# One root for two norms at the block seams, an earlier embedding split, and queries ahead of the context

## What was changed

Three things are done. (1) At the two seams between blocks the sum of the squares of the normed x is formed as the sum of squares of the old x with each tile weighted by (gain squared + EPS), so that the next block's norm needs one root, with EPS squared in place of EPS; the gains of both norms are multiplied once at the start (the second seam's at its place). x itself is normed in place later, under the next block's projections. (2) p is loaded and split at the start of the second block's MLP, and the embedding's first two tiles are multiplied ahead of the norm's sum. (3) The third block norms x first, projects queries, then keys, then the context's part, in a new weight order.

```diff
     w = ("w_in_3", 0, 0)
+    plan.append((("c_q",), DT, [(*w, 2048, 256)]))
+    plan.append((("c_q2",), DT, [(*w, 2304, 128)]))
     plan.append((("c_kv",), DT, [(*w, 2432, 256)]))
     plan.append((("c_kr",), DT, [(*w, 2688, QK_ROPE)]))
...
+TWO_NORMS = {"b2": 0, "c": 1}
+def two_norms_vector(K, ve):
+    for which, gain in enumerate(("final", "g_final_2")):
+        f, factor = K.column(gain, 0, DT), K.two[:, which, 0, :]
+        ve.e.tensor_tensor(factor, f, f, MUL).then_inc(*K.inc("vector_step"))
+        ve.wait_ge(*K.so_far("vector_step"))
+        ve.e.tensor_scalar(factor, factor, EPS, None, ADD).then_inc(*K.inc("vector_step"))
+    ve.e.tensor_tensor(K.two[:, 0, 1, :], K.column("final", 0, DT), K.column("g_mix_2", 0, DT), MUL).then_inc(
...
-def squares_scalar(K, ac, tag, tiles, ready, n=T):
-    ac.prepare(ACT.Ln)
-    for i, ap in enumerate(tiles):
+def squares_scalar(K, ac, tag, tiles, ready, n=T, first=0, last=DT):
+    if last == DT:
+        ac.prepare(ACT.Ln)
+    for i, ap in list(enumerate(tiles))[first:last]:
...
+    if tag not in TWO_NORMS:
+        m = ve.e.tensor_tensor(total, total, square_at(K, i, DT)[:, 0:n], ADD)
+    else:
+        factor = K.two[:, TWO_NORMS[tag], 0, :]
+        if i == 1:
+            ve.e.tensor_scalar(total, total, factor[:, 0:1], None, MUL).then_inc(*K.inc("vector_step"))
+            ve.wait_ge(*K.so_far("vector_step"))
+        m = ve.e.scalar_tensor_tensor(out=total, in0=square_at(K, i, DT)[:, 0:n], scalar=factor[:, i:i + 1], in1=total,
+                                      op0=MUL, op1=ADD)
+    m.then_inc(*K.inc("square_added", (tag, i)))
...
-    ac.activation(g, K.bank(("rms", tag))[:, 0:n], ACT.Ln, bias=K.column("eps", 0), scale=-2.0).then_inc(
+    ac.activation(g, K.bank(("rms", tag))[:, 0:n], ACT.Ln, bias=K.column("eps", tag in TWO_NORMS), scale=-2.0).then_inc(
...
+    r, eps = (K.work[0] if root is None else root)[:, 0:n], EPS * EPS if tag in TWO_NORMS else EPS
     ve.wait_ge(*K.at("guessed", tag))
-    ve.e.scalar_tensor_tensor(out=r, in0=K.bank(("rms", tag))[:, 0:n], scalar=-0.5 * EPS, in1=K.work[2][:, 0:n], op0=ADD,
+    ve.e.scalar_tensor_tensor(out=r, in0=K.bank(("rms", tag))[:, 0:n], scalar=-0.5 * eps, in1=K.work[2][:, 0:n], op0=ADD,
...
-def final_vector(K, ve, tag, gain, added, then=None):
-    r = final_root(K, tag)
-    for i in range(added, DT):
-        add_square(K, ve, tag, i)
-    root_vector(K, ve, tag, root=r)
+def final_vector(K, ve, tag, gain):
+    root_vector(K, ve, tag)
     for k in range(DT):
-        ve.e.scalar_tensor_tensor(out=K.x[:, k, :], in0=K.x[:, k, :], scalar=K.column(gain, k), in1=r, op0=MUL,
-                                  op1=MUL).then_inc(*K.inc("x_final", (tag, k)))
-        if then and k >= 2:
-            add_square(K, ve, then, k - 1)
+        ve.e.scalar_tensor_tensor(out=K.x[:, k, :], in0=K.x[:, k, :], scalar=K.column(gain, k), in1=K.work[0],
+                                  op0=MUL, op1=MUL).then_inc(*K.inc("x_final", (tag, k)))
...
+    final_tensor(K, pe, "final")
...
-    norm_vector(K, ve, "b2", U, x_tiles(K), lambda k: K.column("g_mix_2", k), added=DT - 1)
+    norm_vector(K, ve, "b2", U, x_tiles(K), lambda k: K.two[:, 0, 1, k:k + 1], added=DT - 1)
...
+        add_square(K, ve, "final", i)
+    final_vector(K, ve, "final", "final")
...
+    squares_scalar(K, ac, "final", x_tiles(K), lambda k: K.at("split_lo", ("b2", DT - 1)))
     weights_scalar(K, ac, ("b2_w_v",))
...
+    root_scalar(K, ac, "final")
...
+        split_vector(K, ve, "b2_p", k, V.hi[:, k, :], V.lo[:, k, :], K.work[k])
...
+    ac.wait_ge(K.sem("b2_p_loaded"), 2 * 16)
+    for k in range(2):
+        split_scalar(K, ac, "b2_p", k, V.hi[:, k, :], K.work[k])
...
+    sp.wait_ge(*K.at("split_lo", ("ff2", DT - 1)))
+    for k in range(2):
+        sp.e.dma_start(K.work[k], K.ins["p_t"][k * P:(k + 1) * P, :]).then_inc(K.sem("b2_p_loaded"), 16)
...
 def pe_tensor(K, pe):
-    squares_tensor(K, pe, "pe", DT)
-    K.enter(pe, "ff2")
     w = K.use(pe, ("b2_pe",))
     for k in range(DT):
         feature(K, pe, ("pe", k), w, k * P, K.b2["PV"], ["b2_p"])
+        if k == 1:
+            squares_tensor(K, pe, "pe", DT)
...
-    K.enter(pe, "pe")
-    final_tensor(K, pe, "final2")
...
+        if k == 5:
+            for i in range(1, 4):
+                add_square(K, ve, "c", i)
...
+        if c0 == D - 256:
+            squares_scalar(K, ac, "c", x_tiles(K), lambda k: K.at("x_pe", k), last=4)
...
+    squares_tensor(K, pe, "c", DT)
+    w = K.use(pe, ("c_q",))
+    feature_pair(K, pe, [("cq", 0), ("cq", 1)], w, U, ["c"], held=True)
+    K.spent(w, ("cq", 1))
     squares_tensor(K, pe, "hc", DT, n=CTX)
-    squares_tensor(K, pe, "c", DT)
+    w = K.use(pe, ("c_q2",))
+    feature(K, pe, ("cq", 2), w, 0, U, ["c"], held=True)
+    K.spent(w, ("cq", 2))
     w = K.use(pe, ("c_kv",))
-    for i, (X, tag) in enumerate(((hc, "hc"), (U, "c"))):
-        for j in range(2):
-            feature(K, pe, ("ckv", i, j), w, j * P, X, [tag], n=KV_SIDES[i][0], held=True)
-    K.spent(w, ("ckv", 1, 1))
-    for i in range(2):
+    for j in range(2):
+        feature(K, pe, ("ckv", 1, j), w, j * P, U, ["c"], n=T, held=True)
+    squares_tensor(K, pe, "qa", 3, 3 * P)
+    K.give(("cq", 0), ("cq", 1), ("cq", 2))
+    for j in range(2):
+        feature(K, pe, ("ckv", 0, j), w, j * P, hc, ["hc"], n=CTX, held=True)
+    K.spent(w, ("ckv", 0, 1))
+    for i in (1, 0):
         squares_tensor(K, pe, ("kv", i), 2, 2 * P, KV_SIDES[i][0])
         K.give(("ckv", i, 0), ("ckv", i, 1))
     w = K.use(pe, ("c_kr",))
-    for i, (X, tag) in enumerate(((hc, "hc"), (U, "c"))):
+    for i, (X, tag) in ((1, (U, "c")), (0, (hc, "hc"))):
         feature(K, pe, ("ckr", i), w, 0, X, [tag], width=QK_ROPE, n=KV_SIDES[i][0])
-    K.spent(w, ("ckr", 1))
+    K.spent(w, ("ckr", 0))
     pe.wait_ge(*K.emptied(("ckr", 1)))
     rotary(("rot", "k"), B["kr"][:, CTX:KEYS])
-    for key, tiles in (("c_q", (0, 1)), ("c_q2", (2,))):
-        w = K.use(pe, (key,))
-        for j in tiles:
-            feature(K, pe, ("cq", j), w, j % 2 * P, U, ["c"], held=True)
-        K.spent(w, ("cq", j))
-    squares_tensor(K, pe, "qa", 3, 3 * P)
-    K.give(("cq", 0), ("cq", 1), ("cq", 2))
...
+        if t == 3:
+            final_tensor(K, pe, "final2")
...
+    for i in range(4, DT):
+        add_square(K, ve, "c", i)
+    K.enter(ve, "pe")
...
+    step(tt(K.two[:, 1, 1, :], K.column("g_final_2", 0, DT), gains[:, 0, :], MUL))
+    norm_vector(K, ve, "c", U, x_tiles(K), lambda k: K.two[:, 1, 1, k:k + 1], added=DT,
+                shift=lambda k: modv[:, SHIFT1 + k, 0:1])
     norm_vector(K, ve, "hc", B["hc"], [B["ctx"][:, k, :] for k in range(DT)], lambda k: gains[:, 1, k:k + 1], n=CTX,
                 shift=lambda k: modv[:, SHIFT1 + k, 1:2])
-    norm_vector(K, ve, "c", U, x_tiles(K), lambda k: gains[:, 0, k:k + 1], shift=lambda k: modv[:, SHIFT1 + k, 0:1])
-    for i, (n, c0) in enumerate(KV_SIDES):
+    keys = [("cq", j) for j in range(3)]
+    norm_vector(K, ve, "qa", B["qa"], [K.bank(key) for key in keys], lambda k: K.column("g_q", k), banks=keys)
+    for i in (1, 0):
...
+        if t == 1:
+            for i in range(1, DT):
+                add_square(K, ve, "final2", i)
+        elif t == 4:
+            final_vector(K, ve, "final2", "g_final_2")
...
+    norm_scalar(K, ac, "c", U, x_tiles(K), lambda k: K.at("x_pe", k), K.filled(K.told(("final", "pe"))),
+                shift=lambda k: K.modv[:, SHIFT1 + k, 0:1], squared=4)
+    weights_scalar(K, ac, ("c_q",))
+    K.enter(ac, "pe")
     ac.wait_ge(K.sem("ctx_loaded"), 16)
-    norm_scalar(K, ac, "hc", B["hc"], [B["ctx"][:, k, :] for k in range(DT)],
-                lambda k: K.at("x_final", ("final2", 0)), None, n=CTX,
-                shift=lambda k: K.modv[:, SHIFT1 + k, 1:2])
+    norm_scalar(K, ac, "hc", B["hc"], [B["ctx"][:, k, :] for k in range(DT)], lambda k: K.at("split_lo", ("c", DT - 1)),
+                None, n=CTX, shift=lambda k: K.modv[:, SHIFT1 + k, 1:2])
     ac.wait_ge(*K.at("split_lo", ("hc", DT - 1)))
-    norm_scalar(K, ac, "c", U, x_tiles(K), lambda k: K.at("x_final", ("final2", k)), K.filled(K.told(("final", "pe"))),
-                shift=lambda k: K.modv[:, SHIFT1 + k, 0:1])
-    ac.wait_ge(*K.at("split_lo", ("c", DT - 1)))
+    weights_scalar(K, ac, ("c_q2",))
     weights_scalar(K, ac, ("c_kv",))
-    for i, (n, c0) in enumerate(KV_SIDES):
+    keys = [("cq", j) for j in range(3)]
+    norm_scalar(K, ac, "qa", B["qa"], [K.bank(key) for key in keys], lambda j: K.filled(keys[j]), None, banks=keys)
+    ac.wait_ge(*K.at("split_lo", ("qa", 2)))
+    for i in (1, 0):
...
+            squares_scalar(K, ac, "final2", x_tiles(K), lambda k: K.at("rotated", "k"))
+        elif t == 4:
+            root_scalar(K, ac, "final2")
```

## The program it belongs to

```python
def rmsnorm_2(x, g):
    xf = x.astype(jnp.float32)
    r = lax.rsqrt(jnp.mean(xf * xf, axis=-1, keepdims=True) + EPS)
    return (xf * r).astype(x.dtype) * g
...
# end of the first block, start of the second
return rmsnorm(h, final_norm_w)
h = rmsnorm_2(x, g_mix[i])
proj = h @ w_in[i]
...
# end of the second block
h = rmsnorm_2(x, g_mlp[i])
x = x + jnp.square(jax.nn.relu(h @ w_ff1[i])) @ w_ff2[i]
pe = p[i] @ w_pe[i]
x = x + pe * jax.nn.sigmoid(rmsnorm_2(x, g_pe[i]) @ w_pg[i])
return rmsnorm_2(x, g_final)
...
# start of the third block
hx = modulate(rms_norm(x, g_mix[l]), mx[0], mx[1])
hc = modulate(rms_norm(ctx, g_mix[l]), mc[0], mc[1])
zx = hx @ w_in[l]
conv_x, qa_x, kva_x, kr_x, gt_x = jnp.split(zx, [_OFF_Q, _OFF_KV, _OFF_KR, _OFF_GATE], axis=-1)
qn_x, qr_x = mla_query(qa_x, g_q[l], w_uq[l])      # norms qa_x
kn_x, v_x = mla_kv(kva_x, g_kv[l], w_ukv[l])       # norms kva_x
...
zc = hc @ w_in[l][:, _OFF_KV:_OFF_GATE]
kva_c, kr_c = jnp.split(zc, [KV_LORA], axis=-1)
kn_c, v_c = mla_kv(kva_c, g_kv[l], w_ukv[l])
```

## Where the time went without the edit

| what | before |
|---|---|
| median of 3 runs | 4020.56 us (4020.33 to 4021.47) |
| profiled execution: its own time, its span | 4019.63 us, 4018.3 us |
| TensorE matmul busy | 3582.9 us, 89% |
| VectorE busy | 2114.6 us, 53% |
| ScalarE busy | 1502.9 us, 37% |
| GpSimd busy | 1071.1 us, 27% |
| chain that ended last, by engine | TensorE 69%, VectorE 18%, ScalarE 10%, issue 3% |

### One profiled run, no edit

One profiled execution on the slowest core, in us unless ns is written; L12 is line 12 of the kernel. 1 busy time (PEld: TensorE's weight loads), 2 busy tenths in 40 slices (PEclk: granted clock), 3 DMA queues, 4 the chain that ended last, 5 costly groups with the idle time before them and its releaser, 6 DMA issues.

```text
span 4018.3 us, 40661 instructions
## 1 busy us (share of the span) xinstructions
PE 3582.9 (89%) x16514; PEld 2865.5 (71%) x16514; DVE 2114.6 (53%) x3114; ACT 1502.9 (37%) x2132; POOL 1071.1 (27%) x331
## 2 busy tenths in 40 slices
PE   5888699996999988999799989998598888999998
PEld 4777578885777776888686867786385556777886
DVE  4777643237677766765565245543517984223113
ACT  3555432224666653222344232223422322333222
POOL 0000024431121222444223434333040011343442
PEclk9989799997999998999899999998798988999999
DMA  3111022222222222332210233322120001222221
GB/s 116 53 49 46 22 79 100 95 97 70 84 95 92 97 79 95 123 128 100 74 53 30 90 122 136 137 95 71 60 82 17 15 29 48 98 95 84 95 95 63
DMA packets 56377, 322.16 MB, mean 80 GB/s; under 512 B 5584, under 2 KB 7808, under 8 KB 21248
## 3 DMA queue, kind: packets, MB, share of 16 engines
q1 hardware_dynamic: 56192, 319.57, 22.3%
HBM read 315.22 MB, written 4.34 MB: 80 GB/s over the span
## 4 chain that ended last, share of the span: by engine, by line
PE 69%; DVE 18%; ACT 10%; issue 3%; DMA 0%; DVEq 0%; POOL 0%; SPq 0%; ACTq 0%
PE banks L534 10%; PE banks L536 10%; PE banks L535 10%; PE banks L555 9%; PE banks L556 9%; PE banks L557 9%; DVE c_acc L3015 3%; ACT m_EW L300 2%; ACT work L300 2%; DVE work L623 2%; ACT w_hi L300 1%; DVE ff_mod_sums L1234 1%; DVE w_lo L513 1%; ACT L295 1%; ACT gla_ex L300 1%
## 5 line engine op out<-in xcount | busy, mean ns | idle before, releaser
L513 POOL TENSOR_TENSOR w_lo<-stage,w_hi 128x2048 fp32r<-128x2048 f32 (+1 forms) x213 | 925.2, 4344 | 2374.4 <-ACT w_hi L300 2374.4
L555 PE MATMUL banks<-u_hi,w_hi 128*128 128x512 f32 x1712 | 676.8, 395 | 40.9 <-DVE u_lo L591 34.9
L300 ACT ACTIVATE w_hi<-stage 128x2048 fp32r<-128x2048 f32 (+2 forms) x267 | 485.3, 1819 | 513.7 <-PE banks L536 379.2
L556 PE MATMUL banks<-u_lo,w_hi 128*128 128x512 f32 x1712 | 672.4, 393 | 0.0
L557 PE MATMUL banks<-u_hi,w_lo 128*128 128x512 f32 x1712 | 671.7, 392 | 0.0
L534 PE MATMUL banks<-u_hi,w_hi 128*128 128x512 f32 (+1 forms) x1176 | 475.3, 404 | 9.3 <-DVE u_lo L591 6.5
L535 PE MATMUL banks<-u_lo,w_hi 128*128 128x512 f32 (+1 forms) x1176 | 464.3, 395 | 0.0
L536 PE MATMUL banks<-u_hi,w_lo 128*128 128x512 f32 (+1 forms) x1176 | 463.8, 394 | 0.0
L555 PEld LDWEIGHTS banks<-u_hi,w_hi 128*128 128x128 f32 x1712 | 325.1, 190 | 118.4 <-issue 51.1
L557 PEld LDWEIGHTS banks<-u_hi,w_lo 128*128 128x128 f32 x1712 | 324.7, 190 | 68.7
L556 PEld LDWEIGHTS banks<-u_lo,w_hi 128*128 128x128 f32 x1712 | 325.1, 190 | 67.6 <-issue 0.8
(11 more groups left out here) (391 smaller groups left out, 5854.9 us busy)
## 6 DMA issues: line engine op xcount, KB each, us to landing
stage<-weights SPq DMA_DIRECT2D x247, 1024.0 KB, 4.8
m_decayed<-running_sums SPq DMA_DIRECT2D x32, 512.0 KB, 5.6
ff_mod_w<-mod_weights SPq DMA_DIRECT2D x13, 1024.0 KB, 6.5
ffn_mod_w<-mod_weights SPq DMA_DIRECT2D x11, 1024.0 KB, 6.9
stage<-weights SPq DMA_DIRECT2D x10, 256.0 KB, 3.1
stage<-weights SPq DMA_DIRECT2D x8, 288.0 KB, 3.1
x<-x_t SPq DMA_DIRECT2D x1, 2048.0 KB, 9.0
x_saved<-x SPq DMA_DIRECT2D x1, 2048.0 KB, 6.3
```

Source lines behind the costliest of these rows:

```text
L300: return self.e.activation(out, in_, func, **more)
L513: q.e.tensor_tensor(K.w_lo[:, b, 0:n], K.stage[:, st, 0:n], K.w_hi[:, b, 0:n].bitcast(F32), SUB).then_inc(*K.inc(name, s))
L555: pe.e.matmul(dst[j], hi, X.hi[:, k, :], start=k == 0, stop=False)
L556: pe.e.matmul(dst[j], hi, X.lo[:, k, :], start=False, stop=False)
```

## Timing with the edit

New time over old: 0.989, so faster.

The changed kernel takes 3975.53 us (median of 4 runs, 3975.15 to 3977.91) against 4020.44 us for the kernel before, timed beside it: a ratio of 0.989, 95% interval 0.9877 to 0.9902. The profiled execution took 3975.44 us, with a span of 3974.1 us against 4018.3 us.

A forecast was written before the change was run, and what follows sets the result against it. TensorE was taken to wait at the seams for norms in a row, each a serial chain over all engines. Sum: 4020.6 - 15 - 8 - 22 + 3, about 3978 us; range 3966 to 3992.

The forecast's parts named there:

- One root at the first seam: Seam between blocks one and two: one root serves both norms instead of two, taking 15 us off.
- The embedding: Embedding gate: with p split early, all but the last tile run during the norm; 8 us less.
- The third block: Between blocks two and three: four squares, one root, then queries; projections and norm waits end near 2912; 22 us less.
- the first query matmul: Third block's start: after four squares and one root, queries start near 2844 us.
- TensorE's waits for the context, query and key norms: Third block, ahead of the convolution projections: these norms still follow each other and cost 14 us of waits.
- Taken back: Three sums moved into busy stretches, p's split during the first hidden tiles, small steps at the start: 3 us added.

## Looking back

### Why the prediction was right, and where its sum was not

The main cause is that each of two block seams lost one of two norm chains that stood in a row, and that at the second seam the context's load and norm went behind work that TensorE could already do. The three stretches between landmarks show it: 15.1 us less up to block two's first projection, 9.7 us less between the MLP and the embedding gate, 21.5 us less from the last add to x to the convolution projections. They sum to 46.3 us; losses and gains elsewhere leave 44.2 us of span. With two roots put back at the first seam alone the kernel took 3994.3 us, with two roots at the second seam alone 3988.6 us, with the third block's old order alone 3983.9 us, against 3975.5 us.

- **One root at the first seam, 15 us.** Forecast by comparing with a seam that always had one root. It measured 15.6 us from the last square added to the first projection, 23.7 before and 8.1 after; the three programs with two roots there have 23.5 to 23.7 us, the five with one 8.1. Norming x later, under projections, delays nothing in the next stage: one of its eight steps waits for GpSimd, so that they take 9.74 us and not the 5.39 that the kernel before took for them at its second seam, yet the windowed attention starts 14.9 us earlier than before.
- **The embedding, 8 us.** It measured 9.7 us at the gate, for the reason forecast: seven of eight tiles run under the norm, and the last waits for ScalarE to release a bank.
- **The third block, 22 us.** It measured 21.5 us, and the parts fit: the first query matmul came 12.4 us after the last add where 14 was forecast, and TensorE's waits for the context, query and key norms came to 15.0 us (5.3, 2.8 and 6.9), where 14 was. The forecast took root and order in one sum and was right in that. Neither part alone would have given it: one root in the old order saves 10.7 us, since the context's load then lies open; the new order with two roots, its early squares included, saves 4.8 us.
- **Taken back, 3 us: this term failed in size.** It was to cover the sums moved into busy stretches, the split of p and a few small steps, and it measured 8.5 us: 6.7 in the MLP and 1.8 in block two. In block two, from its first projection to its MLP, all five programs with one root at the first seam take 432.2 to 432.3 us and all three with two roots 430.5; with two roots put back there alone it is 430.5 again. So the 1.8 us come with the one root, and 1.5 of them lie in 24 matmuls behind the attention that run at a lower clock (rows in the last section). The p split cost the MLP 6.7 us, 370.8 to 377.5. ScalarE's queue stands still for p's load, 4.3 us from its last norm split; the weights and the first hidden tile behind it come late; and VectorE's first square then begins just after GpSimd has begun a weight, and takes 4.8 us. TensorE waits 7.29 us for VectorE there instead of 2.05. With the embedding undone alone the MLP is back at 370.7 us; with p loaded earlier alone it takes 373.4 us, so the late load is 4.3 of the 6.7 us, and how the rest divides stays open. Of the 9.7 us at the gate, 3 are left.
- **Not in the sum at all: 6.5 us won behind the convolution projections.** 3.4 us of them are not the idea of the change but its storage: the last MLP's output matmuls run at 389 ns instead of 394 to 397 once a small tensor and one more constant column have moved their operands. The kernel before with these two additions alone shows the same 3.5 us. The other part goes with the clock: attention and gates, with the same matmuls, took 4.3 us less at a granted clock of 0.88 and 1.00 instead of 0.87 and 0.97, while the projections ahead of them took 0.9 us more and the output projections behind them 0.3 us. It does not come from the third block's code: with two roots put back at the first seam alone, the third block as changed, the storage's 3.4 us stay and the rest is gone (1081.5 us to the end, against 1077.8).

The total of 3978 us came within 2.5 us because the last two points, 5.5 us too little taken back and 6.5 us that the sum did not have, nearly cancel. The terms that carried the forecast held; the margin is owed partly to chance. Ends of kernels differ from the sums of their local changes by up to 6 us here: the kernel with p loaded earlier won 4.3 us in the MLP and took 1.8 us more in all.

### What to carry to other kernels

Where a value is normed twice in a row, fold the first norm's gain into the weights of the second's sum of squares: one serial chain over four engines is gone, worth 15 to 17 us here, and the first norm's writes move under later work. After a chain is cut, look at what it used to hide: a load of 6 us came onto the path as soon as the root ahead of it fell. And what is moved early must not put a load's wait into the queue of the engine that feeds the next stage; judge a change of a few us by its own stretch between two landmarks, not by the total.

### What the runs showed of the hardware

The attention has 1308 matmuls and 277 us of VectorE work in every kernel, yet takes 335 to 345 us. Its length goes with TensorE's granted clock. The attention's window in the kernel with the third block's old order, and in that with two roots at the third block:

```profile
3013.00:3348.00 335.00, 287.69 (x1307) 185.76 (x1308) 277.24 (x455) 100.12 (x285) 27.95 (x14) 0.90 0.06 21
```

```profile
3015.00:3354.00 339.00, 290.86 (x1305) 186.57 (x1306) 277.75 (x456) 99.69 (x285) 27.92 (x14) 0.89 0.06 21
```

So it is 335 us at 0.90 of 2.4 GHz and 339 at 0.89; the changed kernel has 341 at 0.88, the kernel before 343 at 0.87, and that with p loaded earlier 344 at 0.86. The clock is at either 2.4 or 1.2 GHz, and in this stage, where TensorE waits for softmax steps over and over, the time at the lower one differs from program to program. No run here controlled it, so what decides it stays open.

The clock also accounts for most of the 1.8 us that block two gave back. The first 24 matmuls of the projection behind its attention take 7.2 us in each of the five programs with one root at the first seam and 5.7 us in each of the three with two. The changed kernel and the kernel before:

```profile
2173.34:2180.50 7.16, 7.16 (x24) 5.71 (x25) 2.35 (x4) 2.40 (x3) 4.59 (x1) 0.76 0.01 3
```

```profile
2188.18:2193.90 5.72, 5.72 (x25) 4.62 (x26) 2.35 (x4) 2.39 (x3) 3.16 (x1) 1.00 0.01 4
```

In the 18 us ahead TensorE had done the same in both, 13.1 us of work at 1.00. Why the clock then falls to the lower level for a while in the one and not in the other stays open.

A VectorE operation with two SBUF inputs that begins while GpSimd makes a weight's low part ends only after it. The square that takes 0.69 us elsewhere, in the changed kernel's timelines of VectorE and GpSimd:

```profile
2382.48 4.81 DVE L2660 TENSOR_TENSOR ff_a<-ff_a 128x512 f32<-128x512 f32 x1 [1.41 <-ACT ff_a L300]
```

```profile
2382.14 4.60 POOL L514 TENSOR_TENSOR w_lo<-stage,w_hi 128x2048 fp32r<-128x2048 f32 x1 [30.37 <-ACT w_hi L300]
```

It ends 0.55 us after GpSimd's does (2387.29 and 2386.74). The same square began 0.3 us behind GpSimd's here, 3.0 us behind with p loaded earlier and 4.1 us behind with the embedding late; it took 4.81, 2.21 and 1.03 us, and ended 0.55 us after GpSimd's each time. In the changed kernel no operation with two SBUF inputs that began well inside a GpSimd weight step ended ahead of it, while 61 adds to x with one input from a PSUM bank did. The Trainium skill, "SBUF — State Buffer", section "Who interferes with whom", says that a VectorE instruction with two SBUF inputs contends with a GpSimd instruction that reads SBUF, and that the one issued first holds the shared ports for its whole instruction; this trace agrees: GpSimd's began first, and the square took 4.81 us for 0.69.

That a matmul's time depends on where its moving operand (the hidden tile that streams through) lies was new as well: 394 to 397 ns before, and 389 ns once the new tensor (32 values of 4 bytes per partition) and one more constant column were allocated ahead of it, 3.5 us over the last MLP. The first-layer matmuls of that MLP, with the same weight ring and a moving operand of their own, follow each other at 0.227 us in either case. What about the place decides it was not tried.
